# A two-layer decoder trunk on one core: the MLP's opening, refills, mid sums and first product's sum put in another order

## The chip, the cores and the metric

The kernel runs on one core of a Trainium2 chip. The metric is the device time of one execution in microseconds (us), lower is better. Engines are named TensorE (PE), VectorE (DVE), ScalarE (ACT), GpSimd (POOL) and SyncE (SP); ACT and SP also issue DMAs, each on a queue of its own.

## The reference

`x` is 1024 tokens by 1024 features in float32. Layer 0 mixes the tokens with a state-space layer beside a gated linear recurrence, layer 1 with windowed attention. Both layers then run the same MLP, which is where the change lies:

```
hn = rms_norm(h, mlp_norm[i])
h  = h + square(relu(hn @ w_mlp_in[i])) @ w_mlp_out[i]      # 1024 -> 4096 -> 1024
```

and after it a gated embedding, `h + (p[i] @ w_ple_up[i]) * sigmoid(rms_norm(h) @ w_ple_gate[i])`. A final RMSNorm ends the trunk.

## The kernel before

**Two MLPs, 32 jobs each.** Each MLP is run as products of blocks in Winograd's form of Strassen's scheme: seven block products instead of eight. A job (`g`) makes 256 output features for all 1024 tokens; jobs 0 to 15 (`UP`) are the first matmul (1024 to 4096 features), jobs 16 to 31 the second, whose inner dimension is cut into four chunks `c` of four jobs `q`. Products of a pair of jobs (a set, `k`) alternate: `product_at(n)` says which job and which of the products `s` = 0 to 6 is number `n`, so a set is 14 products, and a loop over `t` on each engine carries the work of product `t` in that engine's own order. In the last set the two jobs come one after the other. A product is 12 matmuls of 128x128 by 512 (L1202): each float32 operand is held as a rounded high part and a low remainder, and high x high, high x low and low x high are added.

**Weights.** POOL makes sums of quarters of the raw weights (L654, L660, L664, L665), ACT rounds the high parts (`high`), and the low parts are made by DVE (`weight_low`, L2447) for s = 1, 2, 4, 5 and by POOL (`low`, L670) for s = 0, 3, 6, in a ring of five buffers.

**The opening.** Before the first product the residual must be brought up to date: the last matmul units before the MLP (`unit`, L831) leave each of eight tiles m in PSUM, in two accumulators by turns, so unit m+2 waits until tile m is read. DVE's `x_operands(m)` adds tile m to the residual (L2409), waits for ACT to scale it by the norm's gain, makes the difference that the operands need (L2414 or L2419), waits for ACT's rounding, makes the low parts (L2416 or L2422, L2424, L2425) and adds the squares (L1953). ACT's `x_operands` does the scaling, the square and the rounding. In the second MLP the units are half as long as in the first. The operands for s = 4, 5, 6 come later (`x_late`, `cast_late`, `late_difference`, `late_last`, `block_low`); the first of the two differences for s = 6 is made by POOL (`late_operand`, L676).

**The first half, sets 0 to 7.** ACT copies product 0 (`copy(g, 0)`) and product 3 (`copy(g, 3)`) from PSUM into a buffer of four quads, DVE adds the others (`evict_up`), scales by 1/rms (`scaled`, which needs `RSTD`), ACT squares, and DVE makes the mid sums: `first_mid_sums` (L2477, L2478, then `q_ready`), `second_mid_sum` (L2483, `mt_ready`), `last_mid_sum` (L2489, `t4_ready`). The last goes to a single tile `T4`, so it waits until the `T4` of the job before it is stored (L2488). SP stores them in a fixed order: `store_set(g)` 1 MB, then for the pair `store_set(g+1)`, `store_sums(g)` 0.5 MB, `store_last(g)` 0.25 MB, later `store_sums(g+1)`, `store_last(g+1)`. A copy (g, 0) waits for `last_mid_sum` of job g-2 (L1755), and product (g, 3) uses the bank that this copy frees.

**The second half.** `refill(c, s)` loads the operand of product s of chunk c from DRAM into the buffer that product (15 + 4c, s) has just left. SP issues it, in one stream with the stores and the weight loads (`raw`, L379). ACT casts it, DVE makes the low part (L2518). `evict_down` adds the products to the residual. Product 0 (P1 of the scheme) goes into all four quads: it is summed over the chunks in `Z1`, and in the last chunk DVE adds it at s = 0: both right quads in one 128x1024 operation (L2504) and the lower left one (L2505), with waits for its own results between.

**The end.** `h_ready` tells ACT that a residual tile is whole, for the next norm (`x_high`, `square`) and DVE's `x_low` (L2524).

Of the kernel before, what the change touches and what calls it, by code (L numbers as in the profile page):

```python
# [23 lines left out]
P = 128  # L24
# [100 lines left out]
def build(nc, a, out):  # L125
# [147 lines left out]
    with ctx:  # L273
# [80 lines left out]
        def _(sp):  # L354
# [15 lines left out]
            def mlp(i, slabs):  # L370
                w_in, w_out = a["w_mlp_in"][i], a["w_mlp_out"][i]

                def raw(g):
                    if g < UP:
                        src = w_in[:, g * 256:(g + 1) * 256]
                    else:
                        c, q = divmod(g - UP, 4)
                        src = w_out[c * 1024:(c + 1) * 1024, q * 256:(q + 1) * 256]
                    sp.dma_start(SRAW[raw_of(g)][:, :, :, :].rearrange("p k m n -> p k (m n)"),  # L379
                                 src.rearrange("(k p) n -> p k n", p=P)).then_inc(yt_raw_loaded[raw_of(g)], 16)  # L380

                def refill(c, s):
                    sp.wait_ge(S["st_prod"], made(i, UP - 1 + 4 * c, s))
                    if s == 0:
                        for b in range(2):
                            sp.wait_ge(*set_stored(i, 4 * c + 2 + b))
                            sp.wait_ge(mt_stored[b], 16 * (UP // 2 * i + 2 * c + 2))
                        sp.wait_ge(S["t4_stored"], 16 * (UP * i + 4 * c + 4))
                    sp.dma_start(OPF[s][:, 1, :, :], t_dram[i][4 * c:4 * c + 4, :, IN_DRAM[s], :].rearrange("j p n -> p j n"))\
                        .then_inc(x_op_loaded[s], 16)  # L390

                def store_set(g):
                    sp.wait_ge(S["q_ready"], UP * i + g + 1)
                    sp.dma_start(t_dram[i][g][:, 0:4, :], Q[g % 2][:, :, :]).then_inc(stored[g % 2], 16)

                def store_sums(g):
                    sp.wait_ge(S["mt_ready"], UP * i + g + 1)
                    sp.dma_start(t_dram[i][g][:, 4:6, :], MT[g % 2][:, :, :]).then_inc(mt_stored[g % 2], 16)

                def store_last(g):  # L400
                    sp.wait_ge(S["t4_ready"], UP * i + g + 1)
                    sp.dma_start(t_dram[i][g][:, 6, :], T4[:, :]).then_inc(S["t4_stored"], 16)

                raw(0)
                sp.wait_ge(S["w_ready"], slabs)
                raw(1)
                for t in range(PRODUCTS):
                    k, r = divmod(t, 2 * SLOTS)
                    g = 2 * k
                    if k >= SETS // 2 and k % 2 == 0 and r == 0 and k < SETS - 1:  # L410
                        refill((k - SETS // 2) // 2, 6)
                    if k >= SETS // 2 - 1 and k % 2 and r and r % 2 == 0 and k < SETS - 1:
                        refill((k - SETS // 2 + 1) // 2, r // 2 - 1)
                    if 1 <= k <= SETS // 2:
# [194 lines left out]
        def _(pool):  # L609
# [35 lines left out]
            def mlp(i):  # L645
# [26 lines left out]
                def late_operand():  # L672
                    pool.wait_ge(S["op_x_scaled"], X_SCALED * i + 10)
                    pool.wait_ge(S["op_x_sum"], X_SUMS * i + 9)
                    pool.wait_ge(S["op_ready"], READY * i + 12)
                    pool.tensor_tensor(OPF[6][:, 1, :, :], OPF[6][:, 1, :, :], OP[1][:, 0, :, :].bitcast(F32), sub).then_inc(S["op_x_sum"], 1)  # L676

                for k in range(SETS - 1):
# [6 lines left out]
                    if k == 0:  # L685
                        late_operand()
# [760 lines left out]
        def _(act):  # L1447
# [282 lines left out]
            def mlp(i, norm, u0, w0, after, gain):  # L1730
# [36 lines left out]

                def cast(c, s, h):
# [28 lines left out]
                copy(0, 0)  # L1797
                cast_late(i, 4, 9, 9)
                high(8)
                copy(1, 0)  # L1800
                cast_late(i, 5, 9, 9)
                high(9)
                high(10)
# [3 lines left out]
                cast_late(i, 6, 10, 11)  # L1807
                high(12)
                high(13)
                for t in range(10, PRODUCTS + 1):  # L1810
# [17 lines left out]
                    if 1 <= k < SETS // 2:  # L1828
                        if r == 7:
                            copy(g, 3)  # L1830
                        if r == 8:
                            copy(g + 1, 3)
                    kj, rj = divmod(t - 5, 2 * SLOTS)
# [108 lines left out]
        def _(dve):  # L1942
# [458 lines left out]
            def mlp(i, norm, u0, first, after, gain):  # L2401
# [4 lines left out]
                def x_operands(m):  # L2406
                    j = m // 2
# [3 lines left out]
                    dve.nop().then_inc(S["h_ready"], 1)  # L2411
                    dve.wait_ge(S["op_x_scaled"], X_SCALED * i + m + 1)
                    if m % 2 == 0:
                        tt(OPF[2][:, 1, j, :], OPF[2][:, 1, j, :], OPF[0][:, 1, j, :], sub).then_inc(S["op_x_sum"], 1)  # L2414
                        dve.wait_ge(S["op_cast"], cb + 2 * m + 1)
                        tt(OP[0][:, 1, j, :], OPF[0][:, 1, j, :], OP[0][:, 0, j, :].bitcast(F32), sub).then_inc(S["op_ready"], 1)  # L2416
                    else:
                        dve.wait_ge(S["op_x_sum"], X_SUMS * i + m)
                        tt(OPF[1][:, 1, j, :], OPF[1][:, 1, j, :], OPF[2][:, 1, j, :], sub).then_inc(S["op_x_sum"], 1)  # L2419
                        dve.wait_ge(S["op_x_sum"], X_SUMS * i + m + 1)  # L2420
                        dve.wait_ge(S["op_cast"], cb + 2 * m + 1)
# [15 lines left out]
                def late_last():  # L2437
                    dve.wait_ge(S["op_x_sum"], X_SUMS * i + 10)
# [52 lines left out]
                def evict_down(g, s):  # L2491
# [5 lines left out]
                    if s == 0:  # L2497
# [3 lines left out]
                        if c == 3:  # L2501
                            dve.wait_ge(S["st_ev"], ev(i, g, 0))
                            right = H[:, 2 * q:2 * q + 2, rights]
                            tt(right, right, Z1[q][:, :].unsqueeze(1).to_broadcast([P, 2, HALF]), add)  # L2504
                            own(tt(h21, h21, z, add))  # L2505
# [5 lines left out]
                    if s == 6 and c == 3:  # L2511
                        dve.wait_ge(S["st_ev"], ev(i, g, 6))
                        for _ in range(2):
# [20 lines left out]
                for m in range(7):  # L2534
                    x_operands(m)
                weight_low(2)
                x_operands(7)
# [4 lines left out]
                late_difference()  # L2542
                block_low(4, 17)
# [8 lines left out]
                late_last()  # L2552
# [3 lines left out]
                block_low(6, 19)  # L2556
# [8 lines left out]
                for t in range(2 * SLOTS - 1, PRODUCTS + 1):  # L2565
# [16 lines left out]
                    if 1 <= k <= SETS // 2:  # L2582
                        if r == 0:
                            scaled(g - 1)
                        if r == 2:
                            first_mid_sums(g - 2)
                        if r == 3:
                            first_mid_sums(g - 1)
                            second_mid_sum(g - 2)
                            last_mid_sum(g - 2)  # L2590
                        if r == 4:
# [193 lines left out]
```

## Time and profile before

| | us |
|---|---|
| median of three runs (lowest to highest) | 2492.68 (2490.14 to 2494.17) |
| the profiled execution, device time | 2494.89 |
| its span in the trace | 2493.2 |
| PE busy in the span | 2314.5 (93%) |
| first MLP, first to last product | 543.8 to 1206.9 |
| second MLP, first to last product | 1682.1 to 2350 |

The times of rows are us from the start of the span. A timeline row gives the start, the duration, engine, line, operation and how many were merged; in brackets how long the engine had been idle before and what ended that. A row starts when the engine takes the instruction up, so a duration can hold a wait inside the engine. Lines are those of the kernel before. A matmul row says "x2" when two were merged.

### The profile page before, as it was taken

To read this page: it belongs to the slowest core of one execution; us is meant where nothing else is said; L and a number is where in the kernel's file an instruction comes from. 1 tells how busy PE (TensorE), PEld (TensorE's weight loads), DVE (VectorE), ACT (ScalarE), POOL (GpSimd) and SP (SyncE) were. 2 spreads that over 40 slices of the span, in tenths; PEclk is the share of its full clock that TensorE was granted. 3 is DMA by queue.
4 is the path that set the end of the run, shared out by engine and by line. 5 is a ranking of instruction groups with operands and counts; after the bars stand their busy time and mean duration, and the time that the engine had idled before them with its cause. 6 is when DMAs were issued, how large, how long until landed. Compare 5 with 4: busy or idle time off the path is not lost.

```text
span 2493.2 us, 31423 instructions
## 1 busy us (share of the span) xinstructions
PE 2314.5 (93%) x12286; PEld 1860.1 (75%) x12286; DVE 1642.3 (66%) x1917; ACT 939.2 (38%) x1470; POOL 1092.2 (44%) x686
## 2 busy tenths in 40 slices
PE   8998967998999889999998999988899979999997
PEld 6887846786888768887786776666788868887786
DVE  6868279558677677668627355657767776768825
ACT  3120155443333344433312245645333343334315
POOL 4433212145555455555332343645445554565421
PEclk9998978998999999999999999998999999999998
DMA  7372432212343644542113111121334465335111
GB/s 211 101 124 63 120 120 62 94 42 93 127 172 133 211 160 164 174 168 69 51 51 101 34 34 51 45 58 34 152 127 165 153 227 190 118 132 167 41 51 68
DMA packets 226084, 277.86 MB, mean 111 GB/s; under 512 B 33572, under 2 KB 172040, under 8 KB 221832
## 3 DMA queue, kind: packets, MB, share of 16 engines
q1 hardware_dynamic: 212392, 257.14, 31.5%
q10 hardware_dynamic: 13552, 18.81, 2.9%
q8 instruction: 94, 1.54, 0.3%
q14 instruction: 46, 0.38, 0.1%
HBM read 190.53 MB, written 84.21 MB: 110 GB/s over the span
## 4 chain that ended last, share of the span: by engine, by line
PE 64%; DVE 18%; issue 5%; ACT 5%; DMA 4%; POOL 2%; ACTq 1%; SPq 0%; DVEq 0%; POOLq 0%
PE ps L1202 32%; PE ps L831 15%; PE ps L1368 3%; PE ps L982 2%; DMA st_raw<-w_mlp_out_in 2%; PE ps L1400 2%; DVE st_lo L2447 2%; DVE mid_sums L2483 2%; DVE mid_last_sum L2489 1%; ACT quads L1451 1%; PE ps L1328 1%; POOL st_lo L670 1%; DVE quads L2478 1%; DVE stage L1953 1%; DVE hg_queries_keys L2291 1%
## 5 line engine op out<-in xcount | busy, mean ns | idle before, releaser
L1202 PE MATMUL ps<-op,st_hi 128*128 128x512 f32 x3584 | 1128.7, 397 | 74.3 <-ACT quads L1451 31.7
L1202 PEld LDWEIGHTS ps<-op,st_hi 128*128 128x128 f32 x3584 | 682.5, 191 | 233.4 <-issue 61.7
L1202 PE MATMUL ps<-op,st_lo 128*128 128x512 f32 x1792 | 706.7, 394 | 0.0
L670 POOL TENSOR_TENSOR st_lo<-st_raw,st_hi 128x512 fp32r<-128x512 f32 x192 | 306.0, 1596 | 525.6 <-ACT st_hi L1451 524.8
L1202 PEld LDWEIGHTS ps<-op,st_lo 128*128 128x128 f32 x1792 | 342.2, 191 | 73.1
L633 POOL CAST w_hi<-w_raw 128x1024 fp32r<-128x1024 f32 x66 | 74.6, 1131 | 482.4 <-issue 251.5
L1451 ACT ACTIVATE st_hi<-st_sum 128x512 fp32r<-128x512 f32 x256 | 159.0, 628 | 301.4 <-POOL st_sum L664 164.0
L1451 ACT ACTIVATE st_hi<-st_raw 128x512 fp32r<-128x512 f32 x192 | 121.0, 631 | 365.9 <-PE ps L1202 145.5
L2447 DVE TENSOR_TENSOR st_lo<-st_sum,st_hi 128x512 fp32r<-128x512 f32 x256 | 230.7, 910 | 10.9 <-ACT st_hi L1451 9.5
L2510 DVE TENSOR_TENSOR residual<-residual,ps 128x512 f32<-128x512 f32 x192 | 130.9, 682 | 116.7 <-PE ps L1202 116.3
L2518 DVE TENSOR_TENSOR op<-op_raw,op 128x1024 fp32r<-128x1024 f32 x112 | 175.6, 1568 | 39.4 <-ACT op L1451 39.4
L831 PE MATMUL ps<-x_hi,w_hi 128*128 128x512 f32 x544 | 170.3, 394 | 7.5 <-DVE x_lo L2524 3.7
L831 PE MATMUL ps<-x_lo,w_hi 128*128 128x512 f32 x544 | 167.7, 390 | 0.0
L831 PE MATMUL ps<-x_hi,w_lo 128*128 128x512 f32 x544 | 167.6, 389 | 0.0
L635 POOL TENSOR_TENSOR w_lo<-w_raw,w_hi 128x1024 fp32r<-128x1024 f32 x66 | 161.7, 2451 | 5.3
L1451 ACT ACTIVATE op<-op_raw 128x1024 fp32r<-128x1024 f32 (+2 forms) x150 | 147.0, 990 | 8.3 <-DVE op_raw L2439 5.8
L654 POOL TENSOR_TENSOR st_sum<-st_raw 128x512 f32<-128x512 f32 x64 | 86.6, 1352 | 107.2 <-DMA st_raw<-w_mlp_out_in 64.4
L831 PEld LDWEIGHTS ps<-x_hi,w_hi 128*128 128x128 f32 x544 | 101.0, 188 | 33.4 <-issue 6.6
L831 PEld LDWEIGHTS ps<-x_hi,w_lo 128*128 128x128 f32 x544 | 102.1, 188 | 21.5
L831 PEld LDWEIGHTS ps<-x_lo,w_hi 128*128 128x128 f32 x544 | 102.1, 188 | 21.4
L2460 DVE TENSOR_TENSOR quads<-quads,ps 128x512 f32<-128x512 f32 x64 | 43.7, 685 | 112.4 <-PE ps L1202 112.4
L664 POOL TENSOR_TENSOR st_sum<-st_raw 128x512 f32<-128x512 f32 x64 | 113.2, 1768 | 6.5 <-DVE st_lo L2447 6.5
(339 smaller groups left out, 3540.4 us busy)
## 6 DMA issues: line engine op xcount, KB each, us to landing
op_raw<-mid_dram SPq DMA_DIRECT2D x56, 1024.0 KB, 5.2
st_raw<-w_mlp_in_in SPq DMA_DIRECT2D x32, 1024.0 KB, 5.7
mid_dram<-quads SPq DMA_DIRECT2D x32, 1024.0 KB, 3.9
st_raw<-w_mlp_out_in SPq DMA_DIRECT2D x32, 1024.0 KB, 5.9
mid_dram<-mid_sums SPq DMA_DIRECT2D x32, 512.0 KB, 3.5
w_raw<-w_in_even_in SPq DMA_DIRECT2D x20, 512.0 KB, 4.5
residual_dram<-residual ACTq DMA_DIRECT2D x2, 4096.0 KB, 12.8
mid_dram<-mid_last_sum SPq DMA_DIRECT2D x32, 256.0 KB, 2.4
```

Source lines behind the costliest of these rows:

```text
L633: pool.tensor_copy(WH[:, b, :], RAW[:, b, :]).then_inc(S["w_hi_done"], 1)
L635: pool.tensor_tensor(WL[:, b, :], RAW[:, b, :], WH[:, b, :].bitcast(F32), ALU.subtract).then_inc(S["w_ready"], 1)
L654: pool.tensor_tensor(sum_of(g, 2), quarter(g, 1, 0), quarter(g, 1, 1), add).then_inc(S["st_sum"], 1)
L664: pool.tensor_tensor(sum_of(g, 4), quarter(g, 0, 0), quarter(g, 1, 0), sub).then_inc(S["st_sum"], 1)
L670: pool.tensor_tensor(SL[r][:, :, :], x, SH[r][:, :, :].bitcast(F32), sub).then_inc(S["st_lo_pool"], 1)
L831: ins = pe.matmul(acc[:, h, :], w[:, k, :], x[:, k0 + k, h * HALF:(h + 1) * HALF], start=(k == 0 and w is wh and x is xh), stop=(k == kts ...
L1202: ins = pe.matmul(PS[:, o, :], w[:, j, :], OP[s][:, x, j, :], start=(s < 3 and j == 0 and w is SH[r] and x == 0), stop=(j == 3 and w is SL ...
L1368: ins = pe.matmul(PS[:, h, :], w[:, k, :], x[:, k, h * HALF:(h + 1) * HALF], start=(k == 0 and w is whs[s % 2] and x is XAh), stop=last)
L1451: return act.activation(o, i, f, **kw)
L2447: tt(SL[r][:, :, :], sum_of(g, s), SH[r][:, :, :].bitcast(F32), sub).then_inc(S["st_lo"], 1)
L2510: tt(h, h, PS[:, x, :], add).then_inc(S["st_ev"], 1)
L2518: tt(OP[s][:, 1, 2 * h:2 * h + 2, :], OPF[s][:, 1, 2 * h:2 * h + 2, :], OP[s][:, 0, 2 * h:2 * h + 2, :].bitcast(F32), sub)\
```

## The change

- DVE's `x_operands` is cut in three: `x_residual(m)` comes first, then the low parts and squares of the tile before (`x_lows(m-1)`), then the difference `x_sum(m)`.
- `late_operand` leaves POOL; its difference is made by DVE as the first step of `late_last`, which moves up to stand right behind `late_difference`. `block_low(6)` moves ahead of two evictions.
- ACT: `copy(1, 0)` moves ahead of the cast for s = 4 and of `high(8)`; the cast for s = 6 moves ahead of `high(10)`.
- `refill` moves from SP to ACT's instruction stream and so to ACT's queue, at step t - 2.
- DVE's `second_mid_sum` and `last_mid_sum` of the even job move from step 3 to step 2, ahead of `first_mid_sums` of the odd job; `second_mid_sum` of the odd job moves from step 4 to 3. SP's order of stores is as it was.
- In the last chunk the sum `Z1` is added a quad at a time, behind s = 3, 4 and 5 (three 128x512 additions instead of one 128x1024 and one 128x512 behind s = 0), and in the last set `h_ready` for the first tile of a job comes behind s = 5.

```diff
@@ SP
-                    if k >= SETS // 2 and k % 2 == 0 and r == 0 and k < SETS - 1:
-                        refill((k - SETS // 2) // 2, 6)
-                    if k >= SETS // 2 - 1 and k % 2 and r and r % 2 == 0 and k < SETS - 1:
-                        refill((k - SETS // 2 + 1) // 2, r // 2 - 1)
@@ POOL
-                def late_operand():
-                    pool.wait_ge(S["op_x_scaled"], X_SCALED * i + 10)
-                    pool.wait_ge(S["op_x_sum"], X_SUMS * i + 9)
-                    pool.wait_ge(S["op_ready"], READY * i + 12)
-                    pool.tensor_tensor(OPF[6][:, 1, :, :], OPF[6][:, 1, :, :], OP[1][:, 0, :, :].bitcast(F32), sub).then_inc(S["op_x_sum"], 1)
@@ ACT
+                def refill(c, s):
+                    act.wait_ge(S["st_prod"], made(i, UP - 1 + 4 * c, s))
...
+                    act.dma_start(OPF[s][:, 1, :, :], t_dram[i][4 * c:4 * c + 4, :, IN_DRAM[s], :].rearrange("j p n -> p j n"))\
+                        .then_inc(x_op_loaded[s], 16)
@@
                 copy(0, 0)
+                copy(1, 0)
                 cast_late(i, 4, 9, 9)
                 high(8)
-                copy(1, 0)
                 cast_late(i, 5, 9, 9)
                 high(9)
+                cast_late(i, 6, 10, 11)
                 high(10)
                 copy(0, 3)
                 high(11)
                 copy(1, 3)
-                cast_late(i, 6, 10, 11)
@@
+                    kj, rj = divmod(t - 2, 2 * SLOTS)
+                    if kj >= SETS // 2 - 1 and kj % 2 and kj < SETS - 1 and rj % 2 == 0:
+                        refill((kj - SETS // 2 + 1) // 2, rj // 2)
@@ DVE
                 def late_last():
+                    dve.wait_ge(S["op_x_scaled"], X_SCALED * i + 10)
+                    dve.wait_ge(S["op_ready"], rb + 12)
+                    tt(OPF[6][:, 1, :, :], OPF[6][:, 1, :, :], OP[1][:, 0, :, :].bitcast(F32), sub).then_inc(S["op_x_sum"], 1)
@@
-                        if c == 3:
-                            dve.wait_ge(S["st_ev"], ev(i, g, 0))
-                            right = H[:, 2 * q:2 * q + 2, rights]
-                            tt(right, right, Z1[q][:, :].unsqueeze(1).to_broadcast([P, 2, HALF]), add)
-                            own(tt(h21, h21, z, add))
@@
-                    if s == 6 and c == 3:
+                    if c == 3 and s in (3, 4, 5):
+                        h = (h12, h21, h22)[s - 3]
+                        if s != 4:
+                            dve.wait_ge(S["st_ev"], ev(i, g, s // 4 * 3 + 1))
+                        own(tt(h, h, z, add))
+                    if c == 3 and s == 5 and g // 2 == SETS - 1:
+                        dve.wait_ge(S["st_ev"], ev(i, g, 5))
+                        dve.nop().then_inc(S["h_ready"], 1)
@@
-                for m in range(7):
-                    x_operands(m)
-                weight_low(2)
-                x_operands(7)
+                x_residual(0)
+                x_sum(0)
+                for m in range(1, KT):
+                    x_residual(m)
+                    x_lows(m - 1)
+                    x_sum(m)
+                    if m == KT - 1:
+                        weight_low(2)
+                x_lows(KT - 1)
@@
                 late_difference()
+                late_last()
                 block_low(4, 17)
@@
-                late_last()
+                block_low(6, 19)
                 weight_low(11)
                 evict_up(0, 4)
                 evict_up(1, 4)
-                block_low(6, 19)
@@
                         if r == 2:
                             first_mid_sums(g - 2)
+                            second_mid_sum(g - 2)
+                            last_mid_sum(g - 2)
                         if r == 3:
                             first_mid_sums(g - 1)
-                            second_mid_sum(g - 2)
-                            last_mid_sum(g - 2)
-                        if r == 4:
                             second_mid_sum(g - 1)
```

## Rows read from the trace of the kernel before

**Rows 1.** The page's line of TensorE: busy us, share of the span, instructions.

```profile
PE 2314.5 (93%) x12286; PEld 1860.1 (75%) x12286; DVE 1642.3 (66%) x1917; ACT 939.2 (38%) x1470; POOL 1092.2 (44%) x686
```

**Rows 2.** PE's longest wait by engine: us in total, times, longest.

```profile
PE ps L1202 <- ACT quads L1451: 31.7, 17, 5.1
```

**Rows 3.** Timeline, second MLP's opening, DVE: tiles 0, 7; PE: unit 7, first product.

```profile
1634.98 1.23 DVE L2409 TENSOR_TENSOR residual<-ps,residual 128x1024 f32<-128x1024 f32 x1 [4.83 <-PE ps L831]
...
1688.37 1.21 DVE L2409 TENSOR_TENSOR residual<-ps,residual 128x1024 f32<-128x1024 f32 x1
...
1672.61 0.73 PE L831 MATMUL ps<-mid_hi,w_hi 128*128 128x512 f32 x2 [0.20 <-DVE residual L2409]
...
1682.11 0.70 PE L1202 MATMUL ps<-op,st_hi 128*128 128x512 f32 x2 [3.76 <-issue]
```

**Rows 4.** Timeline, first MLP's opening, POOL, DVE, ACT and PE at product 7.

```profile
559.95 4.61 POOL L676 TENSOR_TENSOR op_raw<-op_raw,op 128x2048 f32<-128x2048 f32 x1
...
561.00 5.70 DVE L2430 TENSOR_TENSOR op<-op_raw,op 128x2048 fp32r<-128x2048 f32 x1 [3.57 <-ACT op L1451]
...
567.92 0.63 ACT L1451 ACTIVATE st_hi<-st_sum 128x512 fp32r<-128x512 f32 x1 [7.02 <-POOL st_sum L664]
...
569.18 1.19 PE L1202 MATMUL ps<-op,st_hi 128*128 128x512 f32 x2 [4.22 <-ACT quads L1451]
```

**Rows 5.** Timeline, set 3 of the first MLP: mid sums, a POOL operation, product 49.

```profile
688.81 1.77 DVE L2478 TENSOR_TENSOR quads<-quads 128x512 f32<-128x512 f32 x1
690.51 1.77 DVE L2483 TENSOR_TENSOR mid_sums<-quads,mid_sums 128x512 f32<-128x512 f32 x1
...
697.31 0.68 DVE L2489 TENSOR_TENSOR mid_last_sum<-quads,mid_sums 128x512 f32<-128x512 f32 x1
...
691.70 1.73 POOL L665 TENSOR_TENSOR st_sum<-st_raw,st_sum 128x512 f32<-128x512 f32 x1
...
698.85 0.70 PE L1202 MATMUL ps<-op,st_hi 128*128 128x512 f32 x2 [0.23 <-ACT quads L1451]
```

**Rows 6.** Set 3's stores: SP's issues, and each one's us from issue to landing.

```profile
690.61 0.34 SPq L394 DMA_DIRECT2D mid_dram<-quads  x1
...
mid_dram<-quads SPq DMA_DIRECT2D x1, 1024.0 KB, 3.9
...
694.01 0.32 SPq L402 DMA_DIRECT2D mid_dram<-mid_last_sum  x1
...
mid_dram<-mid_last_sum SPq DMA_DIRECT2D x1, 256.0 KB, 2.4
```

**Rows 7.** Timeline, PE behind gaps of middle length (products 17, 18; 200; second MLP's 17).

```profile
601.90 1.22 PE L1202 MATMUL ps<-op,st_hi 128*128 128x512 f32 x2 [2.72 <-DVE st_lo L2447]
...
606.12 0.62 PE L1202 MATMUL ps<-op,st_hi 128*128 128x512 f32 x2
...
1135.22 0.73 PE L1202 MATMUL ps<-op,st_hi 128*128 128x512 f32 x2 [2.14 <-DVE st_lo L2447]
...
1748.22 1.17 PE L1202 MATMUL ps<-op,st_hi 128*128 128x512 f32 x2 [2.27 <-DVE st_lo L2447]
```

**Rows 8.** Chain of waits, first MLP, sets 7 and 8: two transfers; then PE at products 105, 118.

```profile
850.58 7.93 DMA mid_dram<-mid_last_sum
...
870.93 9.42 DMA st_raw<-w_mlp_out_in
...
860.15 1.19 PE L1202 MATMUL ps<-op,st_hi 128*128 128x512 f32 x2 [5.13 <-ACT quads L1451]
...
907.78 1.19 PE L1202 MATMUL ps<-op,st_hi 128*128 128x512 f32 x2 [7.58 <-issue]
```

**Rows 9.** Timeline, set 14 of the first MLP: an eviction's last step, the PE gap behind.

```profile
1138.47 1.75 DVE L2505 TENSOR_TENSOR residual<-residual,p_sum 128x512 f32<-128x512 f32 x1
...
1141.00 1.22 PE L1202 MATMUL ps<-op,st_hi 128*128 128x512 f32 x2 [2.76 <-DVE st_lo L2447]
```

**Rows 10.** Timeline, end of the first MLP, DVE: low part of tile 6.

```profile
1215.16 1.29 DVE L2524 SCALAR_TENSOR_TENSOR x_lo<-residual,vectors,x_hi 128x1024 fp32r<-128x1024 f32 x1 [1.28 <-ACT x_hi L1451]
```

More of the change, by code:

```diff
@@ L380, in raw @@
                                  src.rearrange("(k p) n -> p k n", p=P)).then_inc(yt_raw_loaded[raw_of(g)], 16)
[L382 to L390, printed above, removed]
                 def store_set(g):
@@ L684, in mlp @@
                         low(g, 3)
-                    if k == 0:
-                        late_operand()
                     for g in (2 * k, 2 * k + 1):
@@ L1766, in squared @@
                     fn(Q[g % 2][:, :, :], Q[g % 2][:, :, :], ACT.Square).then_inc(S["q_squared"], 1)
+                def refill(c, s):
+                    act.wait_ge(S["st_prod"], made(i, UP - 1 + 4 * c, s))
+                    if s == 0:
+                        for b in range(2):
+                            act.wait_ge(*set_stored(i, 4 * c + 2 + b))
+                            act.wait_ge(mt_stored[b], 16 * (UP // 2 * i + 2 * c + 2))
+                        act.wait_ge(S["t4_stored"], 16 * (UP * i + 4 * c + 4))
+                    act.dma_start(OPF[s][:, 1, :, :], t_dram[i][4 * c:4 * c + 4, :, IN_DRAM[s], :].rearrange("j p n -> p j n"))\
+                        .then_inc(x_op_loaded[s], 16)
                 def cast(c, s, h):
@@ L2404, in mlp, with x_residual @@
                 lefts, rights = slice(0, HALF), slice(HALF, T)
-                def x_operands(m):
-                    j = m // 2
+                def x_residual(m):
                     dve.wait_ge(S["acc_done"], u0 + m + 1)
@@ L2411, in x_operands, with x_sum @@
                     dve.nop().then_inc(S["h_ready"], 1)
+                def x_sum(m):
+                    j = m // 2
                     dve.wait_ge(S["op_x_scaled"], X_SCALED * i + m + 1)
@@ L2414, in x_operands @@
                         tt(OPF[2][:, 1, j, :], OPF[2][:, 1, j, :], OPF[0][:, 1, j, :], sub).then_inc(S["op_x_sum"], 1)
-                        dve.wait_ge(S["op_cast"], cb + 2 * m + 1)
-                        tt(OP[0][:, 1, j, :], OPF[0][:, 1, j, :], OP[0][:, 0, j, :].bitcast(F32), sub).then_inc(S["op_ready"], 1)
                     else:
@@ L2419, in x_operands, with x_lows @@
                         tt(OPF[1][:, 1, j, :], OPF[1][:, 1, j, :], OPF[2][:, 1, j, :], sub).then_inc(S["op_x_sum"], 1)
+                def x_lows(m):
+                    j = m // 2
+                    dve.wait_ge(S["op_cast"], cb + 2 * m + 1)
+                    if m % 2 == 0:
+                        tt(OP[0][:, 1, j, :], OPF[0][:, 1, j, :], OP[0][:, 0, j, :].bitcast(F32), sub).then_inc(S["op_ready"], 1)
+                    else:
                         dve.wait_ge(S["op_x_sum"], X_SUMS * i + m + 1)
-                        dve.wait_ge(S["op_cast"], cb + 2 * m + 1)
                         tt(OP[1][:, 1, j, :], OPF[1][:, 1, j, :], OP[1][:, 0, j, :].bitcast(F32), sub).then_inc(S["op_ready"], 1)
@@ L2510, in evict_down @@
                     tt(h, h, PS[:, x, :], add).then_inc(S["st_ev"], 1)
-                    if s == 6 and c == 3:
+                    if c == 3 and s in (3, 4, 5):
[6 more added lines that the diff above has]
+                        dve.nop().then_inc(S["h_ready"], 1)
+                    if c == 3 and s == 6:
                         dve.wait_ge(S["st_ev"], ev(i, g, 6))
-                        for _ in range(2):
+                        for _ in range(1 if g // 2 == SETS - 1 else 2):
                             dve.nop().then_inc(S["h_ready"], 1)
```

## The prediction

> **What bounds the kernel now.** The page comes first: TensorE is busy for 93% of the span [rows 1], so only its gaps can be won, with the slower clock behind some of them. The list of waits says where they are. The largest single one is TensorE waiting for ACT's copies of product 0, 31.7 us in 17 times [rows 2], all in the openings and first halves of the two MLPs. I then read the timeline of each gap over 0.3 us and followed back who released it. A product takes 2.72 us at the full clock, so a set of 14 takes 38.1 us; set 3 of the first MLP runs from copy to copy with a gap of only 0.23 us [rows 5]. In this steady stretch a copy releases product (g+1, 3) just in time, and anything that makes it later is paid in full, set by set.
>
> **The second MLP's opening, -14.5 us.** DVE handles tile 0 at 1634.98 and tile 7 at 1688.37 [rows 3]: 53.4 us for seven steps, 7.6 each, because it adds the tile, waits for ACT to scale, waits for ACT to round, and only then reads the next accumulator. A unit lasts about 5.5 us (1672.61 to the gap's start at 1682.11 - 3.76 = 1678.35) [rows 3]. After the change ACT works on tile m while DVE makes the low parts of m-1. DVE's own operations come to 4.4 us a tile (the addition 1.2 [rows 3], the squares of the same size 1.2, and on average three operations of 128x512 at 0.65, after the 0.68 of [rows 5]) and some 1 us of POOL's collisions, my estimate from four weight operations of POOL in that stretch, so the units set the pace: 7 x (7.6 - 5.5) = 14.7, less 0.2 for a somewhat later square. In the first MLP the units are twice as long and hide all this; there the last tile's low parts come behind tile 7's addition, +0.5 us. Bounds for the second MLP: -8 (DVE still late by collisions) and -15.5.
>
> **The rest of the openings, -2 us each.** POOL's `late_operand` runs 559.95 to 564.56 and DVE's low part for s = 4, taken up at 561.00, ends at 566.7, 5.70 us [rows 4]; with no POOL in its way four times the 0.6 of a 128x512 operation [rows 5], 2.3 to 2.4, would do. ACT gets POOL's sum only then, and copy (1, 0), queued behind it, releases product 7 at 569.18 after a gap of 4.22 [rows 4]. After the change copy (1, 0) is at 560 and product 7 starts when product 6 ends, 569.18 - 4.22 = 565.0, plus the 0.5 from above. But DVE now does both differences for s = 6 first, 2 x 2.3 us, POOL getting in between, so the low part for s = 4 ends near 568 and product 8 starts near 570 instead of 574 (569.18 and some 5 us at the lower clock). Everything down to 1/rms is 4 us earlier. The next two gaps are that of product 17 (stays, shorter) and that of copy (2, 0), 3.4 us shorter by the new order; product 21 then meets the wait described next, and most of the gain is lost. Left: -2 us, between -5 and +1.
>
> **The mid sums, +33 us.** The order before is first sums of both jobs, then second and last sum of the even one. DVE and POOL take turns here: each DVE sum is taken up for 1.77 us where the same kind takes 0.68 with POOL idle, and POOL's L665 takes 1.73 [rows 5]. The odd job's first sums end at 690.5 and SP stores its set at 690.61 [rows 5, 6]. SP stores in a fixed order, so `store_last` of the even job stands behind that set and the even job's sums. The set lands 3.9 us after its issue; T4 is issued at 694.01 and lands 2.4 later, 696.4 [rows 6], 5.8 us behind the set's issue, with 1.75 MB back to back. DVE's next T4 write is at 697.31 [rows 5]: 0.9 us of slack. After the change two sums more stand before the odd job's first sums: 2 x 1.7 = 3.4 us. The set is then issued at 694.0, T4 lands at 694.0 + 5.8 = 699.8, and DVE's last sum starts 2.4 us later than now. Behind it are copy (g+1, 0) and product (g+1, 3): the gap grows from 0.23 to 2.65 us. Behind gaps of 2.72 and 2.27 TensorE ran its first pair in 1.22 and 1.17 us, at the lower clock, behind one of 2.14 in 0.73 [rows 7]; product 17 then took 606.12 - 601.90 = 4.2 us instead of 2.7. I take 1.1 us a set for it. So 3.5 us in each of sets 2 to 6 of both MLPs; two of the ten already have gaps that shrink, -2 together: 33 us. Bounds: 0 a set if POOL does not get in (then T4 lands in time) and 4.9 with the full clock loss.
>
> **Refills, +2 us.** In set 7 T4's transfer takes 7.93 us, since SP's queue holds refills ahead of it, and product 105 waits 5.13 [rows 8]. On ACT's queue the refill stands beside it, but the same 2.75 MB must be moved, and the set is issued 3.4 us later: the gap stays, +1 us in each MLP. In set 8 the weight load of 9.42 us [rows 8] should be about 3 shorter, since the refill for s = 4 is issued only when ACT has seen the load before it; the new order of sums takes the 3.4 back, so product 118's gap of 7.58 stays: 0, bounds -8 and +3. A refill is issued three products, 8.2 us, ahead of its cast, so ACT rarely waits. Its seven issues a chunk take about 0.4 us each of ACT's time, beside its slack.
> The Trainium skill ("DMA: Bandwidth & Descriptors", Issuing engines are not separate DMA queues) says that DMAs started by different engines run on the same 16 DMA engines and interleave. By that rule the move gains nothing but order, which is how the sum above treats it; if a queue of its own freed T4 from the refill entirely, set 7 would give back some 5 us in each MLP, and the sum would be 10 us lower.
>
> **P1's sum, -12 us.** In set 14 the two additions behind s = 0 hold up the next weight's low part; L2505 ends at 1140.2 and product 201 starts at 1141.00 after a gap of 2.76, the one before it waited 2.14 [rows 7, 9]. With only the 0.68 us addition from PSUM at s = 0 both gaps close: 2.1 + 2.8 and 1.4 of slower clock in the first MLP, 5.5 in the second. Three additions of about 0.7 come later, when DVE waits for TensorE. At the end of each MLP `h_ready` comes earlier and saves the 1.28 us that DVE waited for ACT [rows 10], but DVE is full there and has two additions more: +0.8 each.
>
> **Sum.** -14.5 + 0.5 - 2 x 2 (each MLP) + 33 + 2 - 12 + 1.6 = +6.6 us. The profiled execution took 2494.9 us of device time for a span of 2493.2, the median of three is 2492.7; I add the difference to the median: **2499 us**.
>
> **Rivals.**
> 1. *T4 is in time: faster.* POOL does not get between DVE's two moved sums, or the stores run faster when issued together. It decides at less than 0.9 us of delay. For it: the last sum, at 697.31, took 0.68, so POOL is not in the way everywhere. Against: POOL's four sums fall into just this stretch, and DVE's from 688.81 on were taken up for 1.77 [rows 5]. The 33 us go, and set 2 to 7's small gaps with them: 2466. The Trainium skill ("SBUF — State Buffer", on the shared port pair) says that a two-input DVE operation and a GpSimd operation exclude each other for the whole instruction; the 1.77 against 0.68 agrees, and this speaks against the rival.
> 2. *T4 is late, but the clock holds.* The gaps stay at 2.4, as behind the 2.14 us gap [rows 7]: 11 us less, 2488.
> 3. *The second MLP's opening gains half.* POOL's weight splits hold DVE in each tile: +8, 2507; with full clock loss up to 2514.
> 4. *The change does not do what it says*: the moved refill does not leave T4's way, as above. It is in the sum already; if it does, 2489.
>
> **How the numbers follow.** My forecast (T4 late with clock loss) 0.55, rival 1 0.17, rival 2 (with the freed T4) 0.16, rival 3 0.12. The forecast's own range is 2489 to 2510. For 8 in 10 I leave out the lower end of rival 1 and the top of rival 3: 2473 to 2512. A measurement here can tell about 0.2%, 5 us, from no change. Faster by more: rival 1, half of rival 2, a little of the forecast: 0.28. Within: 0.22. Slower: 0.50.
>
> **What would show it.** In the profile after: DVE's L2409 of the second MLP spaced 5.5 us; product 7 with no gap; the copy of the odd job in sets 2 to 6 released by DVE's last mid sum, that by the store of `mid_last_sum`, and a PE gap near 2.6 us with half the clock behind it; no gap at products 200 and 201. If the gaps in sets 2 to 6 are below 1 us, the prediction is wrong and the kernel faster; if tiles stay 7 us apart, it is wrong the other way.

## The result and the profile after

The kernel after takes **2511.72 us** (median of five, 2506.93 to 2521.6) where the kernel before, run beside it, takes 2490.5 (2488.52 to 2494.17): ratio 1.0089, 95% interval 1.0063 to 1.0116, so 16 to 29 us slower. The forecast was 6.6 us slower. The profiled execution took 2521.6 us for a span of 2519.9, the slowest of the five, so the two profiles stand 26.7 us apart.

The page's line of TensorE in the kernel after, which answers to [rows 1]:

```profile
PE 2320.2 (92%) x12286; PEld 1867.6 (74%) x12286; DVE 1661.2 (66%) x1927; ACT 937.8 (37%) x1470; POOL 1093.5 (43%) x684
```

PE's longest waits (us in total, times, longest), as [rows 2]; lines have moved, L1180 is the product's matmul, L1429 ACT's:

```profile
PE ps L1180 <- ACT quads L1429: 60.5, 16, 6.9
PE ps L1180 <- issue: 24.0, 2, 12.1
```

and from DVE's list of waits, the kernel before first, then the kernel after:

```profile
DVE mid_last_sum L2489 <- DMA mid_dram<-mid_last_sum: 13.6, 6, 4.6
DVE mid_last_sum L2489 <- DMA mid_dram<-mid_last_sum: 50.8, 16, 6.8
```

The wait for ACT's copies has not shrunk, it has nearly doubled: 31.7 to 60.5 us. Behind it stands DVE's wait for T4's store, 50.8 us instead of 13.6. The timeline of set 3 of the first MLP, the set of [rows 5, 6], shows how the one makes the other:

```profile
689.93 1.67 DVE L2483 TENSOR_TENSOR mid_sums<-quads,mid_sums 128x512 f32<-128x512 f32 x1
691.64 1.66 DVE L2489 TENSOR_TENSOR mid_last_sum<-quads,mid_sums 128x512 f32<-128x512 f32 x1
693.22 1.78 DVE L2477 TENSOR_TENSOR mid_sums<-quads 128x512 f32<-128x512 f32 x1
694.92 1.78 DVE L2478 TENSOR_TENSOR quads<-quads 128x512 f32<-128x512 f32 x1
...
697.58 0.92 SPq L392 DMA_DIRECT2D mid_dram<-mid_last_sum  x1
...
702.68 0.69 DVE L2489 TENSOR_TENSOR mid_last_sum<-quads,mid_sums 128x512 f32<-128x512 f32 x1 [2.58 <-DMA mid_dram<-mid_last_sum]
703.49 0.60 ACT L1429 ACTIVATE quads<-ps 128x512 f32<-128x512 f32 x1 [4.06 <-DVE mid_last_sum L2489]
704.23 1.19 PE L1180 MATMUL ps<-op,st_hi 128*128 128x512 f32 x2 [2.75 <-ACT quads L1429]
```

The even job's last sum is ready at 693.3, but SP has `store_set(g + 1)` ahead of `store_last(g)`, and the odd job's first sums end only at 696.7. So T4 is issued at 697.58 and DVE waits for its landing until 702.68. Product 49 starts after 2.75 us instead of the 0.23 of [rows 5]. The DMA view of the stretch 696.4 to 698 gives the kilobytes and the time from issue to landing (us) when the three are issued within 0.9 us:

```profile
mid_dram<-quads SPq DMA_DIRECT2D x1, 1024.0 KB, 3.9
mid_dram<-mid_sums SPq DMA_DIRECT2D x1, 512.0 KB, 4.8
mid_dram<-mid_last_sum SPq DMA_DIRECT2D x1, 256.0 KB, 5.0
```

The view by windows (us, PE busy, granted clock, DMA share, GB/s) shows what the clock adds behind such a gap, here in product 49 and the stretch behind it:

```profile
704.20:708.50 4.30, 4.27 (x12) 0.63 0.18 65
708.50:712.00 3.50, 3.50 (x17) 1.00 0.04 8
```

A product of 2.72 us takes 4.30: most of it ran at the lower level, 1.2 GHz. The ten gaps at products 35, 49, 63, 77 and 91 of both MLPs are 2.63 to 3.03 us, but for one of 6.46. From product 21 to 91 the first MLP takes 20.8 us more than before (215.9 against 195.1), the second 24.6 more.

**Sets 7 and 8.** The chain of waits in set 7 of the first MLP, as in [rows 8]:

```profile
868.48 9.20 DMA mid_dram<-mid_last_sum
...
879.32 38.24 PE ps L1180 x156
917.56 11.86 issue
```

T4's transfer takes 9.20 us where it took 7.93, and product 105 waits 6.92 instead of 5.13. Product 118 waits 11.86 instead of 7.58. Together +5.4 us in the first MLP (products 91 to 119) and +6.4 in the second. What product 118 waits for is plain in the timeline, of the kernel after:

```profile
916.23 1.67 DVE L2489 TENSOR_TENSOR mid_last_sum<-quads,mid_sums 128x512 f32<-128x512 f32 x1
...
923.85 0.43 SPq L388 DMA_DIRECT2D mid_dram<-mid_sums  x1
...
928.72 0.60 ACT L1429 ACTIVATE p_sum<-ps 128x512 f32<-128x512 f32 x1 [8.98 <-DMA mid_dram<-mid_sums]
929.42 1.19 PE L1180 MATMUL ps<-op,st_hi 128*128 128x512 f32 x2 [11.86 <-issue]
```

ACT's copy into `Z1`, whose first two tiles lie where the even job's mid sums lay, waits until these are stored. They are ready by 916.2 and issued at 923.85, again behind the odd job's set. In the kernel before the same copy waited for the same store, less long:

```profile
907.09 0.60 ACT L1451 ACTIVATE p_sum<-ps 128x512 f32<-128x512 f32 x1 [3.42 <-DMA mid_dram<-mid_sums]
```

**The second MLP's opening**, as in [rows 3], tiles 0, 4 and 7, what lies on DVE ahead of tile 7, and PE:

```profile
1650.80 1.22 DVE L2399 TENSOR_TENSOR residual<-ps,residual 128x1024 f32<-128x1024 f32 x1 [4.83 <-PE ps L809]
...
1674.16 1.22 DVE L2399 TENSOR_TENSOR residual<-ps,residual 128x1024 f32<-128x1024 f32 x1
...
1685.42 1.78 DVE L2421 TENSOR_TENSOR op<-op_raw,op 128x512 fp32r<-128x512 f32 x1
...
1686.62 1.73 POOL L646 TENSOR_TENSOR st_sum<-st_sum,st_raw 128x512 f32<-128x512 f32 x1
1687.13 1.77 DVE L2422 TENSOR_TENSOR op<-op_raw,op 128x512 fp32r<-128x512 f32 x1
...
1688.82 2.31 DVE L1944 TENSOR_TENSOR stage<-stage,stage 128x1024 f32<-128x1024 f32 x1
...
1691.78 1.22 DVE L2399 TENSOR_TENSOR residual<-ps,residual 128x1024 f32<-128x1024 f32 x1
...
1693.88 1.22 PE L1180 MATMUL ps<-op,st_hi 128*128 128x512 f32 x2 [3.07 <-DVE op L2416]
```

From tile 0 to tile 6 the tiles are 5.4 us apart (32.6 us for six steps) instead of 7.6, TensorE runs its eight units without a gap, and the first product starts with none. But tile 7 comes 8.4 us after tile 6: DVE took up L2421, L2422 and the square for 1.78, 1.77 and 2.31 us, with POOL's weight sums between them. The first product stops 3.07 us for the last low part, and the next starts 7.54 us after it. From tile 0 to product 4: 57.1 us instead of 65.6, so 8.6 less.

**The rest.** The first MLP's first product comes 4.0 us earlier (539.75 against 543.78). That can't be counted as a gain: in five kernels of the experiments below that leave this opening as it was, the first product starts anywhere from 539.97 to 544.00, so single executions differ by as much ahead of the MLP. Product 7 has no gap, and products 200 and 201 have none, as forecast. Product 8 waits 2.65 us, but for the low part of its weight (L2447), not for that of its operand, which the forecast named and which ends at 564.0. From product 1 to 21 the first MLP is 1.4 us shorter, from 4 to 21 the second 5.7. Behind product 119, up to the second opening and to the end, 5.4 and 5.8 us less.

### The profile page after: what moved, and what is told of

Same layout as the page of the kernel before. It is cut to its first block, busy times and chain, and to the rows that moved or that the text cites. A ratio compares the mean times of both kernels' runs of the same rounds, so it can differ in the third digit from the quotient of the medians.

```text
span 2519.9 us, 31425 instructions
## 1 busy us (share of the span) xinstructions
PE 2320.2 (92%) x12286; PEld 1867.6 (74%) x12286; DVE 1661.2 (66%) x1927; ACT 937.8 (37%) x1470; POOL 1093.5 (43%) x684
## 4 chain that ended last, share of the span: by engine, by line
PE 69%; DVE 17%; issue 5%; DMA 4%; ACT 2%; POOL 1%; ACTq 1%; SPq 0%; DVEq 0%; POOLq 0%
PE ps L1180 35%; PE ps L809 16%; DMA mid_dram<-mid_last_sum 3%; PE ps L1346 3%; DVE quads L2468 2%; PE ps L960 2%; PE ps L1378 2%; DVE st_lo L2447 2%; DVE quads L2478 1%; DVE mid_sums L2477 1%; PE ps L1306 1%; DVE hg_queries_keys L2282 1%; PE ps L1319 1%; PE ps L1330 1%; DVE mid_sums L2483 1%
## 5 line engine op out<-in xcount | busy, mean ns | idle before, releaser
L1180 PE MATMUL ps<-op,st_hi 128*128 128x512 f32 x3584 | 1136.3, 399 | 97.9 <-ACT quads L1429 60.5
L1180 PEld LDWEIGHTS ps<-op,st_hi 128*128 128x128 f32 x3584 | 689.2, 193 | 255.4 <-issue 93.4
L1180 PE MATMUL ps<-op,st_lo 128*128 128x512 f32 x1792 | 711.1, 397 | 0.0
L1180 PEld LDWEIGHTS ps<-op,st_lo 128*128 128x128 f32 x1792 | 345.1, 193 | 74.1
L1429 ACT ACTIVATE st_hi<-st_sum 128x512 fp32r<-128x512 f32 x256 | 158.8, 627 | 326.1 <-POOL st_sum L650 165.8
L1429 ACT ACTIVATE st_hi<-st_raw 128x512 fp32r<-128x512 f32 x192 | 120.8, 630 | 364.3 <-PE ps L1180 168.2
L2447 DVE TENSOR_TENSOR st_lo<-st_sum,st_hi 128x512 fp32r<-128x512 f32 x256 | 225.9, 892 | 13.2 <-ACT st_hi L1429 12.1
L2521 DVE TENSOR_TENSOR op<-op_raw,op 128x1024 fp32r<-128x1024 f32 x112 | 181.7, 1623 | 16.9 <-ACT op L1429 16.9
L1429 ACT ACTIVATE op<-op_raw 128x1024 fp32r<-128x1024 f32 (+2 forms) x150 | 146.8, 988 | 1.3 <-DMA op_raw<-mid_dram 1.0
L640 POOL TENSOR_TENSOR st_sum<-st_raw 128x512 f32<-128x512 f32 x64 | 92.3, 1442 | 95.3 <-DMA st_raw<-w_mlp_out_in 51.8
L650 POOL TENSOR_TENSOR st_sum<-st_raw 128x512 f32<-128x512 f32 x64 | 113.1, 1768 | 4.2 <-DVE st_lo L2447 4.2
```

The lines of the kernel that those rows point to most:

```text
L640: pool.tensor_tensor(sum_of(g, 2), quarter(g, 1, 0), quarter(g, 1, 1), add).then_inc(S["st_sum"], 1)
L650: pool.tensor_tensor(sum_of(g, 4), quarter(g, 0, 0), quarter(g, 1, 0), sub).then_inc(S["st_sum"], 1)
L1180: ins = pe.matmul(PS[:, o, :], w[:, j, :], OP[s][:, x, j, :], start=(s < 3 and j == 0 and w is SH[r] and x == 0), stop=(j == 3 and w is SL ...
L1429: return act.activation(o, i, f, **kw)
L2447: tt(SL[r][:, :, :], sum_of(g, s), SH[r][:, :, :].bitcast(F32), sub).then_inc(S["st_lo"], 1)
L2521: tt(OP[s][:, 1, 2 * h:2 * h + 2, :], OPF[s][:, 1, 2 * h:2 * h + 2, :], OP[s][:, 0, 2 * h:2 * h + 2, :].bitcast(F32), sub)\
```

## The experiments

Twelve kernels, each compared with the kernel before on its own chip; "x us" is the ratio's distance from 1 times the median of before.

### The order of the mid sums alone, and all of the change but it

```diff
 if r == 2:
     first_mid_sums(g - 2)
+    second_mid_sum(g - 2)
+    last_mid_sum(g - 2)
 if r == 3:
     first_mid_sums(g - 1)
-    second_mid_sum(g - 2)
-    last_mid_sum(g - 2)
-if r == 4:
     second_mid_sum(g - 1)
```

That is the edit on the kernel before. Its expectation:

> The kernel before with one part of the change: second and last mid sum of the even job at step 2, ahead of the first sums of the odd job. Theory A (the store of T4 stands behind the odd job's set, which is now issued 3.4 us later): gaps of 2.6 to 3 us and the lower clock behind them at products 35, 49, 63, 77, 91 of both MLPs, 4.5 us a set, and more in sets 7 and 8: 45 to 60 us slower than before. Rival B (the loss of the whole change lies in the refills on ACT's queue and in sets 7 and 8): under 15 us slower.

The reverse of it on the kernel after:

> The changed kernel with the old order of the mid sums put back, all else as changed. Theory A: the gaps in sets 2 to 6 fall back to 0.3 us, those of the opening and of P1's sum stay away: 25 to 35 us faster than before. Rival B: as slow as the changed kernel less at most 10 us, so 10 us slower than before or more.

Measured: the new order alone 2542.95 against 2492.58, ratio 1.0212 (1.019 to 1.0235), +53 us; the change without it 2454.03, ratio 0.9841 (0.9825 to 0.9858), -40 us. Alone it gives gaps of 2.6 to 3.4 us in sets 2 to 7 and 12.06 at product 118; without it those of sets 2 to 6 are 0.20 to 0.79, and the one at product 105 is 1.90; the gap at product 118 is 10.77, as TensorE comes there 3 us sooner (it starts 90.6 us after product 91, before it was 91.1). The other four parts together are a gain, and this one order outweighs them. It costs far more than the 33 us forecast.

### T4's store ahead of the odd job's set

```diff
 if r == 4:
-    store_set(g - 1)
     store_sums(g - 2)
     store_last(g - 2)
+    store_set(g - 1)
```

On the kernel after, with the new order of sums:

> The changed kernel, mid sums in the new order, but SP stores the even job's sums and its T4 ahead of the odd job's set. Theory A: T4 of the even job lands before DVE needs the tile again, the waits for its store and the gaps at products 35 to 91 go: 45 us or more faster than the changed kernel, 25 to 40 us faster than before. Rival C (DVE's and POOL's turns make DVE's last sum late by themselves, whatever SP does): within 10 us of the changed kernel.

Measured: 2454.74, ratio 0.9844 (0.9828 to 0.9861). The timeline of its set 3:

```profile
687.78 0.32 SPq L392 DMA_DIRECT2D mid_dram<-mid_last_sum  x1
...
694.46 0.68 DVE L2489 TENSOR_TENSOR mid_last_sum<-quads,mid_sums 128x512 f32<-128x512 f32 x1
695.17 0.32 SPq L392 DMA_DIRECT2D mid_dram<-mid_last_sum  x1
695.26 0.60 ACT L1429 ACTIVATE quads<-ps 128x512 f32<-128x512 f32 x1 [1.50 <-DVE mid_last_sum L2489]
696.00 0.70 PE L1180 MATMUL ps<-op,st_hi 128*128 128x512 f32 x2 [0.19 <-ACT quads L1429]
```

T4 is issued as soon as it is made, DVE's list of waits has no wait for a store of T4 any more, and the gap is 0.19 us with DVE's sums in the new order. That settles the mechanism in sets 2 to 6 (gaps of 0.12 to 0.27 us, but for one of 1.03): the new order costs nothing in itself there; its cost is the fixed order of SP's stores behind it.

### Refills back on SP, with the rest of the change

Edit: `refill` and its two calls return to SP from ACT.

> The changed kernel with the refills back in SP's stream and queue. Theory A with refills neutral: within 5 us of the changed kernel. Rival B (the refills on ACT's queue cost in sets 7 and 8, where T4's store took 9.2 us and product 118 waited 11.9 us): 8 to 15 us faster than the changed kernel, with the gap at product 118 back at 8 us.

Measured: 2515.08, ratio 1.0096 (1.0079 to 1.0113), not to be told from the change itself. Product 118 waits 12.07, so the refill's move isn't what made that gap longer. Product 105 waits less, 3.10 us instead of 6.92: here SP issues the next refill behind T4's store, and T4's transfer takes 5.2 us instead of 9.20.

```profile
867.25 0.93 SPq L402 DMA_DIRECT2D mid_dram<-mid_last_sum  x1
...
869.52 1.22 SPq L389 DMA_DIRECT2D op_raw<-mid_dram  x1
```

From product 91 to 119 this trace is 3.3 and 3.7 us shorter than that of the kernel after, but the medians don't show it. Beside the new order of sums, the refill's move brings no gain in the kernel's time, and a loss at product 105.

### Each of the other parts alone on the kernel before

The sum over the quads, edit: the last chunk's two additions at s = 0 out, the three at s = 3, 4, 5 and the earlier `h_ready` in.

> The kernel before with P1's sum added a quad at a time and the earlier h_ready, nothing else. My step: gaps at products 200 and 201 of both MLPs close, 12 us less, 1.6 us more at the ends: 10 us faster than before. From the changed kernel's trace, which has no gap over 0.2 us after product 119: 14 to 16 us faster.

`x_operands` in three steps:

> The kernel before with DVE's tile work cut in three steps, nothing else. My step: 14 us faster than before, all of it in the second MLP's opening. From the changed kernel's trace, where DVE is late at tile 7 by POOL's three operations and product 0 of the second MLP stops for 3.1 us: 7 to 9 us faster.

The refills on ACT's queue:

> The kernel before with the refills on ACT's queue, nothing else. My step (order only, set 7's gap stays): 0 to 2 us slower than before. Rival 4 (T4's store no longer stands behind a refill): the gap of 5.1 us at product 105 goes in both MLPs, 8 to 12 us faster.

`late_operand` on DVE, with the moves of `late_last`, `block_low(6)`, `copy(1, 0)` and the cast for s = 6:

> The kernel before with the difference for s = 6 on DVE instead of POOL, late_last and block_low(6) earlier, and ACT's copy(1, 0) and cast earlier, nothing else. My step with the old order of mid sums: product 7's gap goes, a gap of 2 us comes at product 8, 4 us faster in each MLP: 8 us. If the lower clock behind the gaps weighs more: up to 14 us faster.

| alone on the kernel before | ratio (95%) | us | forecast (terms of the prediction) |
|---|---|---|---|
| sum over the quads | 0.9962 (0.9949 to 0.9976) | -9.5 | -10.4 |
| three steps | 0.9966 (0.9954 to 0.9977) | -8.5 | -14.0 |
| refills on ACT's queue | 0.9957 (0.9943 to 0.9971) | -10.7 | +2 |
| late operand and its moves | 0.9976 (0.9966 to 0.9985) | -6.0 | -4 |
| order of the mid sums | 1.0212 (1.019 to 1.0235) | +52.8 | +33 |
| sum of the five | | +18.1 | +6.6 |
| the change | 1.0089 (1.0063 to 1.0116) | +22 | |

The four gains come to -34.7, and the change without the new order measured -40: the parts add up within the intervals. The refill is the surprise: from product 91 to 119 its trace is 5.8 us shorter than before in the first MLP and 5.0 in the second, which is about all of its gain. Timeline of its kernel in set 7 of the first MLP, SP's and ACT's queues, DVE and PE:

```profile
848.43 0.32 SPq L392 DMA_DIRECT2D mid_dram<-mid_last_sum  x1
...
848.54 0.38 ACTq L1761 DMA_DIRECT2D op_raw<-mid_dram  x1
...
853.00 0.69 DVE L2488 TENSOR_TENSOR mid_last_sum<-quads,mid_sums 128x512 f32<-128x512 f32 x1 [1.19 <-DMA mid_dram<-mid_last_sum]
...
854.55 0.70 PE L1188 MATMUL ps<-op,st_hi 128*128 128x512 f32 x2 [1.68 <-ACT quads L1437]
```

In the kernel before, SP issues this refill (846.90) right ahead of the odd job's set (847.30), and T4, issued at 850.58, lands behind both. Here it is issued 0.1 us behind T4's store, T4 is free 4.5 us after its issue instead of 7.93, and product 105 waits 1.68 instead of 5.13.

### The old order of sums with T4's store first

The same edit of the stores on the kernel before (the first), on the change without the new order of sums (the second), and this with the new order in set 8 alone (the third):

> The kernel before with one edit: SP stores the even job's sums and T4 ahead of the odd job's set. Theory A: in sets 2 to 6 of before T4 lands 0.9 us ahead of its next write, so nothing changes there; in set 7 T4 leaves the queue before the set and behind one refill, the gap of 5.1 us at product 105 shrinks to 2 us or less, and the gap of 7.6 us at product 118 by 2 us: 8 to 14 us faster than before. If the order of stores matters only with the new order of sums: within 3 us of before.

> The changed kernel with the old order of mid sums and SP storing the even job's sums and T4 ahead of the odd job's set. Theory A: no wait for T4 either way in sets 2 to 6; the sums of job 14, whose store ends the gap of 10.8 us at product 118, leave the queue ahead of job 15's set: gap of 7 us there; 36 to 46 us faster than before (e2_old_mid_order was 38.6 faster).

> As e9_best, but in set 8 alone the mid sums in the new order, so that job 14's sums are made and stored ahead of job 15's first sums. Theory A: the gap at product 118 falls to 3 to 5 us as in e3_t4_store_first, the short gaps of e2_old_mid_order at product 105 stay: 3 to 6 us faster than e9_best, 40 to 50 us faster than before.

Measured: 2488.82, ratio 0.9991 (0.9982 to 1.0); 2461.74, ratio 0.9885 (0.9869 to 0.9901); 2459.97, ratio 0.9877 (0.9859 to 0.9895). All three miss what was expected. The second was meant to be the best version and is worse than the change without the new order, at 0.9841. Its row of ACT in set 3:

```profile
695.93 0.60 ACT L1429 ACTIVATE quads<-ps 128x512 f32<-128x512 f32 x1 [2.25 <-DMA mid_dram<-quads]
```

The copy of the odd job no longer waits for DVE's last sum. It waits for the landing of the odd job's set, which now stands behind T4 and was issued at 691.67. I had not counted this second condition of the same copy. Gaps of sets 2 to 6 grow to 0.7 to 1.1 us and that of product 105 from 1.90 to 5.12 (a refill shares the stretch), which more than takes back the gain at product 118 (10.77 to 6.75): from product 21 to 119 of both MLPs this trace is 1.4 us longer, 578.3 against 576.9. That is the sign and not the size. The ratios are some 11 us apart, and the profiled execution of the change without the new order was the slowest of its four (2462.84, median 2454.03), so the rest stays open.

The other two show the same second condition. In the first, which should have been 8 to 14 us faster, product 105 waits 3.22 instead of 5.13 and product 118 6.73 instead of 7.58, but the gaps of sets 2 to 6 grow to 0.68 to 1.18. So the order of the stores does something with the old sums too, and the two effects nearly cancel. In the third, product 118's gap falls to 3.03 and 2.70 as expected, while product 105's is still 5.09 and 5.14 and products 120 and 121 now wait 1.0 to 1.5 each; it can't be told from the second.

### Each order where it suits

```diff
 if r == 4:
-    store_set(g - 1)
+    if k < SETS // 2:
+        store_set(g - 1)
     store_sums(g - 2)
     store_last(g - 2)
+    if k == SETS // 2:
+        store_set(g - 1)
...
 if r == 2:
     first_mid_sums(g - 2)
-    second_mid_sum(g - 2)
-    last_mid_sum(g - 2)
+    if k == SETS // 2:
+        second_mid_sum(g - 2)
+        last_mid_sum(g - 2)
 if r == 3:
     first_mid_sums(g - 1)
+    if k < SETS // 2:
+        second_mid_sum(g - 2)
+        last_mid_sum(g - 2)
+if r == 4:
     second_mid_sum(g - 1)
```

This is the edit on the kernel after, SP first and then DVE:

> The kernel after with the old order of sums and of stores in sets 2 to 7, and in set 8 alone the new order of the sums with T4's store ahead of the odd job's set. Theory: the two orders suit different stretches. In sets 2 to 7 the odd job's copy waits for two things, DVE's last sum (T4 stored) and the landing of its set, so the set must be stored first; in set 8 only the refill of operand s = 0 waits, for T4 and all the sums, and they must be stored first. Then the gaps of sets 2 to 6 stay at 0.2 to 0.7 us and that of product 105 at 1.6 to 1.9, as with the old order of the sums, and product 118's gap is near 3, as where set 8 had the new order, instead of 10.77: 2 x 7.7 us less, of which some 2 x 1.5 come back at products 120 and 121. Against 2454.0: about 2441 to 2449, ratio 0.980 to 0.983. Rival: product 118's gap is paid for by the products behind it, since DVE is late with the low parts after it in any order (the gap of 6.75 turned into 3.03 gave 2 us in the two MLPs together): then 2450 to 2454, ratio 0.983 to 0.985.

Measured: **2445.59** (2442.16 to 2452.38), ratio 0.982 (0.9806 to 0.9834): 45 us faster than before and the fastest kernel here, though its interval touches that of the change without the new order (0.9825 to 0.9858). Gaps: 0.12 to 0.68 us in sets 2 to 6, 1.56 and 2.25 at product 105 (the theory has 1.6 to 1.9), 3.11 at product 118 in both MLPs (near 3). Timeline at product 118:

```profile
885.96 0.34 SPq L388 DMA_DIRECT2D mid_dram<-mid_sums  x1
885.97 1.66 DVE L2492 TENSOR_TENSOR mid_last_sum<-quads,mid_sums 128x512 f32<-128x512 f32 x1
...
890.20 1.19 PE L1183 MATMUL ps<-op,st_hi 128*128 128x512 f32 x2 [3.11 <-issue]
```

The even job's sums are stored at the instant they are ready, and the copy into `Z1` follows. The expectation says that in set 8 the refill waits for the sums. The rows above, before and after, show that it is this copy; the edit and its gain are the same.

## Why the prediction was wrong

The direction was right and so was the place; the size was not (+6.6 us for a measured 16 to 29), and one part had the wrong sign. The steps that failed are the price of the slower clock in the mid sums' term, what the refills' term gave for sets 7 and 8, and the size of the second opening.

1. **The mid sums: the mechanism as forecast, the term too small.** Set 3's first sum starts at 688.62, before it was at 685.90, so 2.7 us are taken off: the odd job's set was issued at 694.0 (forecast 694.0) and T4 landed at 699.9 (forecast 699.8); the gap was 2.75 (forecast 2.65). What failed is "I take 1.1 us a set" for the clock. From product 21 to 91 of both MLPs 45.4 us were lost for a forecast of 33: 27 by longer gaps (forecast 22) and 18 by the clock (forecast 11), 1.8 a set. One of the gaps is the 6.46, in a set where DVE's sums came 2.6 us later against TensorE's products than in set 3. [Rows 7] had part of it: product 17 behind a gap of 2.72 took 4.2 us instead of 2.7, which is 1.5. I mixed that with a milder case, although my gap of 2.65 lay beside the 2.72. The 1.5 would still have been low: product 35 of the first MLP took 5.26 us behind a gap of 2.79.
2. **Sets 7 and 8: a term mis-read.** I gave them +2 in all; from product 91 to 119 they cost 11.8 in the two MLPs. Some 3 of it is the clock behind product 91, and 7.0 goes when the refills are back on SP: that is product 105, item 3. For set 8 I named the weight load of 9.42 us in the chain [rows 8] as what product 118 waits for. It waits for the copy into `Z1`, before the change as after it, and that for the storing of the even job's sums, which the new order of sums holds back behind the odd job's set: once more "SP stores in a fixed order", which I applied to T4 and not to `store_sums`. The gap at product 118 is 4.3 and 4.5 us longer. Not all of that is lost, as gaps ahead of it shrink: with the new order alone product 118 waits 12.06, and from product 91 to 119 it takes 1.9 and 4.1 us more than before. That a chain follows one releaser at a time, and that a wait for several ends with the last, is the trap here: the timeline around the gap has the row of ACT at 907.09.
3. **The refill, sign wrong in itself.** Rival 4 was true beside the old order of sums (-10.7, as its "some 5 us in each MLP"), and not beside the new one. "The same 2.75 MB must be moved" is right, but what counts is which bytes stand ahead of T4's. In the kernel after, ACT issues the refill at 866.64, 1.8 us ahead of T4's store at 868.48, and T4 takes 9.20 us; alone, it issues it 0.1 behind, and T4 takes 4.5. The rule of the Trainium skill that I weighed ("DMA: Bandwidth & Descriptors", Issuing engines are not separate DMA queues) says that DMAs started by different engines run on the same 16 DMA engines and interleave. The trace agrees: both kernels issue the refill on ACT's queue and T4's store on SP's, and the store took 9.20 us with the refill ahead of it and 4.5 with it behind. I read "nothing but order" as "nothing".
4. **The second MLP's opening: -8.5 instead of -14.0** (-14.5 and the +0.5 for the first MLP). The pace of 5.5 us a unit held for six steps, 5.4 us each; POOL's collisions made the last one 8.4. My 1 us a tile for POOL was an average; it fell on the one tile that the first product needs, and TensorE stopped there for 3.07 us. That is rival 3, with 5.5 us lost for the 8 it named; it had 0.12.
5. **The rest of the openings** gained 6.0 for a forecast of 4, **P1's sum** 9.5 for 10.4, with the gaps at products 7, 200 and 201 gone: these sizes held, though product 8 waited for something else than the prediction named.
6. Rival 1 (T4 in time) is excluded by the timeline, rival 2 (the clock holds) by the granted 0.63 behind the gap.

In the sum: the five parts alone, as measured, give +18, where the terms gave +6.6. The mid sums alone, sets 7 and 8 with them, are 20 us above their term, the opening is 6 above; the refill made up for 13 of it alone, but beside the new order it is not there.

Left open: why executions of the kernel after spread over 15 us where those of before spread over 6. In the set with the gap of 6.46 T4's store took the same 5.00 us as in its neighbours; ahead of the sums DVE's two scalings took 4.54 us instead of the 2.35 of the set before, beside POOL's work on the weights. Whether such slips make the spread was not tried.

## What to carry to other kernels

When work is reordered on one engine, write down beside it the order in which the queue behind it issues: a store in a fixed stream is as late as the latest of its predecessors, and pulling two sums forward delayed the very transfer that they were meant to free. List every condition of the copy or product that sets the pace, not the one that ended last in one trace; removing the last one uncovers the next (T4's landing, then the set's landing), and the best order can differ between the steady sets and the seam. Price the clock behind a gap from the rows whose gaps are nearest, with their whole spread, not from a mean with milder ones.

## What the runs showed of the hardware that I had not expected

- Behind gaps of 2.6 to 3.0 us in a stream that was otherwise dense, eight of nine products took 4.1 to 4.3 us instead of 2.72 (granted clock 0.63 in one of them) and the ninth 5.26 (0.50). The length of the gap alone doesn't give the price: behind one of 5.41 us a product took 5.26 (0.50), behind one of 6.62 no more than 4.19; behind one of 1.90 us it took 4.42, behind one of 2.25 only 2.85.
- Three stores of 1 MB, 0.5 MB and 0.25 MB issued within 0.9 us landed in order, after 3.9, 4.8 and 5.0 us from their own issue. Beside a refill of 1 MB that was issued 1.8 us ahead on another queue, the last of three such took 9.20.
- The same 0.25 MB store took 7.93 us with a 1 MB refill issued 3.7 us ahead of it on its own queue, and 4.48 with it 0.1 us behind on ACT's, the 1 MB set standing 3.3 to 3.4 us ahead in both; the kernel was 10.7 us faster for it. With the set only 0.9 us ahead it took 9.20 with a refill 1.8 us ahead on ACT's queue, and 5.2 with the refill on its own queue behind it.
